# Overlapping two groups of a chunked recurrence so that their 64x64 matmuls share five runs between the full-array products

**Trace summary.** One profiled execution on the slowest core, in us unless ns is written; L12 is line 12 of the kernel. 1 busy time (PEld: TensorE's weight loads), 2 busy tenths in 40 slices (PEclk: granted clock), 3 DMA queues, 4 the chain that ended last, 5 costly groups with the idle time before them and its releaser, 6 DMA issues. The chain is left out here.

```text
span 1088.1 us, 29940 instructions; the slowest of 8 cores (1065.3 to 1088.1 us)
## 1 busy us (share of the span) xinstructions
PE 1013.1 (93%) x11184; PEld 771.8 (71%) x11184; DVE 594.7 (55%) x980; ACT 498.5 (46%) x793; POOL 271.3 (25%) x687
## 2 busy tenths in 40 slices
PE   7999899999799999999999999999889998879995
PEld 6777667778587777666766776666668776658784
DVE  4121455564363454555464645566764487478775
ACT  4111343444534435354444444444665455557663
POOL 0100100000024554555555455555510000000000
PEclk9999899999788888999999999999999999988887
DMA  8711711101243211222222222225894499489880
GB/s 221 172 39 39 179 39 39 40 1 40 62 106 72 51 26 35 41 44 41 44 47 44 47 44 46 44 56 132 285 270 138 136 330 315 145 247 314 258 286 19
DMA packets 142252, 123.37 MB, mean 113 GB/s; under 512 B 71536, under 2 KB 112256, under 8 KB 142112
## 3 DMA queue, kind: packets, MB, share of 16 engines
q1 hardware_dynamic: 122864, 109.60, 36.0%
q0 software_dynamic: 1920, 6.09, 2.7%
q10 hardware_dynamic: 17328, 5.77, 2.4%
HBM read 114.61 MB, written 6.83 MB: 112 GB/s over the span
## 5 line engine op out<-in xcount | busy, mean ns | idle before, releaser
L259 PE MATMUL PS<-x_high,high 128*128 128x512 f32 (+1 forms) x480 | 206.3, 430 | 2.5 <-DVE low L246 1.6
L261 PE MATMUL PS<-x_high,low 128*128 128x512 f32 (+1 forms) x480 | 184.6, 385 | 0.0
L260 PE MATMUL PS<-x_low,high 128*128 128x512 f32 (+1 forms) x480 | 184.4, 384 | 0.0
L246 DVE TENSOR_TENSOR low<-late_raw,high 128x1024 fp32r<-128x1024 f32 (+1 forms) x105 | 125.2, 1200 | 51.0 <-ACT high L240 49.5
L240 ACT CAST high<-late_raw 128x1024 fp32r<-128x1024 f32 (+1 forms) x105 | 107.5, 1032 | 46.8 <-PE PS L261 43.8
L2134 POOL TENSOR_TENSOR substitution_term<-blocks_inverted,blocks 64x15 f32<-64x15 f32 (+7 forms) x240 | 88.2, 368 | 116.5 <-DMA blocks<-maps_out 84.4
L259 PEld LDWEIGHTS PS<-x_high,high 128*128 128x128 f32 x480 | 94.2, 196 | 30.6 <-issue 10.1
L261 PEld LDWEIGHTS PS<-x_high,low 128*128 128x128 f32 x480 | 94.9, 198 | 17.4
L260 PEld LDWEIGHTS PS<-x_low,high 128*128 128x128 f32 x480 | 95.4, 199 | 8.5
L2136 POOL TENSOR_TENSOR blocks_inverted<-blocks_inverted,substitution_term 64x15 f32<-64x15 f32 (+7 forms) x240 | 89.9, 375 | 34.5 <-POOL substitution_term L2134 0.4
L246 DVE TENSOR_TENSOR low<-raw,high 128x1024 fp32r<-128x1024 f32 (+1 forms) x41 | 49.8, 1216 | 49.4 <-ACT high L240 49.3
(11 more groups left out here) (331 smaller groups left out, 2023.1 us busy)
## 6 DMA issues: line engine op xcount, KB each, us to landing
raw<-in_w_in SPq DMA_DIRECT2D x37, 512.0 KB, 4.8
late_raw<-in_w_ffn_in SPq DMA_DIRECT2D x25, 512.0 KB, 7.7
late_raw<-in_w_in SPq DMA_DIRECT2D x16, 512.0 KB, 12.5
late_raw<-in_w_ckv SPq DMA_DIRECT2D x15, 512.0 KB, 7.4
more_raw<-in_w_ffn_in SPq DMA_DIRECT2D x15, 512.0 KB, 7.7
late_raw<-in_w_ffn_out SPq DMA_DIRECT2D x15, 512.0 KB, 7.1
extra_raw<-in_w_in SPq DMA_DIRECT2D x13, 512.0 KB, 5.5
maps_out<-update_maps ACTq DMA_DIRECT2D x32, 128.0 KB, 2.6
```

The source lines that it names most:

```text
L246: self.nc.vector.tensor_tensor(low, self.view(self.raw, self.raw_of[n], shape), high, ALU.subtract).then_inc(self.lo_out, 1)
L259: mm(out, left[0], right[0], start=start, stop=False, skip_group_check=shared)
L260: mm(out, left[0], right[1], start=False, stop=False, skip_group_check=shared)
L261: return mm(out, left[1], right[0], start=False, stop=stop, skip_group_check=shared)
```

**Timings so far.**

- median time: 1072.51 us (1072.41 to 1119.27, 3 runs)
- profiled execution, slowest core: 1088.1 us (its cores: 1065.3 to 1088.1)
- TensorE busy: 1013.1 us, 93%
- VectorE busy: 594.7 us, 55%
- ScalarE busy: 498.5 us, 46%
- GpSimd busy: 271.3 us, 25%
- mean granted TensorE clock by core: 0.936 to 0.984

**Reference program.**

```python
# inside one layer: differential attention, this recurrence, gates, cross-attention, SwiGLU
w_log = -jax.nn.softplus(-(rw_w0[l] + jnp.tanh(rw_wd) @ rw_w2[l])) - 0.5
decay = jnp.exp(-jnp.exp(w_log))
a_ic = jax.nn.sigmoid(rw_a0[l] + rw_ad @ rw_a2[l])
kk = heads(kf * rw_k_k[l]); kk = kk / max(norm(kk), 1e-12)
y = _rwkv7_recurrence(r_h, heads(decay), k_h, v_h, -kk, kk * a_h)

def step(state, inp):                      # per token, 16 heads, state 64 x 64
    r_t, w_t, k_t, v_t, a_t, b_t = inp
    sa = einsum('bhvk,bhk->bhv', state, a_t)
    state = state * w_t[:, :, None, :] + sa[..., None] * b_t[:, :, None, :] + v_t[..., None] * k_t[:, :, None, :]
    return state, einsum('bhvk,bhk->bhv', state, r_t)
```

**Modification.** The order of the small steps is changed on TensorE, ScalarE and VectorE. `carries` and the two `news` steps of group n-1, which stood late in `group(n - 1)`, now follow `join16(n)` in `group(n)`; `turn_32` follows `join32` directly; the state steps 2 and 3 move down one run each; the loop runs one group longer. `join16` writes into free columns of `FRONT`, `turn_32` into free columns of `CHAIN`, and the norm sums into a bank of the projections, with the waits that follow from it. The projections of the decay and the rate (`lora_half`) are cut into 64x64 tiles instead of 64x128, and the copy of `TC32` moves from ScalarE to VectorE. The feature slots are placed to match. The diff, cut to its core:

```diff
...
         READ, YS = 2 * P - CHUNK, P
+        JOIN, TURN, OWN_MAPS = 3 * P, CHUNK, P
...
             def lora_half(i, half):
 
 
-                if half:
-                    pe.wait_ge(sig_ready, 4 * i + 2)
-                elif i >= 2:
+                if i or half:
+                    pe.wait_ge(sig_ready, 4 * i + 2 * half)
+                if half == 0 and i >= 2:
                     pe.wait_ge(up_in[i % 2], 32 * (i // 2))
                 for which in range(2):
-                    rows = slice(LORA * which, LORA * which + LORA)
-                    mm(PS[:, CHAIN + which, :], up[rows, i % 2, :], lora[rows, halves(half)], start=True,
-                       stop=True).then_inc(lora_mm, 1)
+                    for c in range(2):
+                        last = mm(PS[half_of(c), CHAIN + which, :], up[half_of(which), i % 2, half_of(c)],
+                                  lora[half_of(which), halves(half)], start=True, stop=True)
+                    last.then_inc(lora_mm, 1)
...
             def norm_half(i, half):
 
                 pe.wait_ge(k_squared, 2 * i + half + 1)
-                if half == 0:
-                    pe.wait_ge(sig_ready, 4 * i + 4)
-                else:
-                    pe.wait_ge(clamped, 2 * i + 1)
                 for h in range(2):
-                    last = mm(PS[half_of(h), CHAIN, :], m.c(C_HSUM)[half_of(h), half_of(h)], dirn[half_of(h), halves(half)],
-                              start=True, stop=True)
+                    last = mm(PS[half_of(h), F_BANK[half], :], m.c(C_HSUM)[half_of(h), half_of(h)],
+                              dirn[half_of(h), halves(half)], start=True, stop=True)
                 last.then_inc(ksum_mm, 1)
...
+            def decay_in(n):
+
+                i, half = (n + 1) // G + 1, (n + 1) % G
+                return (i, half) if i < PAIRS and half < 2 else None
+
+            def next_decay(n):
+
+                if decay_in(n) is not None:
+                    lora_half(*decay_in(n))
+
+            def decay_taken(n):
+
+                if decay_in(n) is not None:
+                    i, half = decay_in(n)
+                    pe.wait_ge(sig_ready, 4 * i + 2 * half + 2)
...
                     pe.wait_ge(carry_out, n - 1)
-                elif n == 1:
-                    pe.wait_ge(kv_out, 1)
+                if n:
+                    pe.wait_ge(x_out, 2 * n - 1)
+                if own_in(n - 1):
+                    pe.wait_ge(own_out, n // G + 1)
...
-                if n:
-                    pe.wait_ge(turn32_out, n)
-                else:
-                    pe.wait_ge(km_out, 1)
+                pe.wait_ge(km_out, n + 1)
...
                 pe.wait_ge(first_h, n + 1)
                 pe.wait_ge(bm_out, n // 2 + 1)
-                if n:
-                    pe.wait_ge(qw_out, n)
-                wait_beside_chain(n)
+                pe.wait_ge(kv_out, n + 1)
                 for l, cc, h, tk in tiles_of(n):
                     p = side(cc, h)
-                    last = mm(PS[half_of(cc), CHAIN + p, l * ODD:(l + 1) * ODD],
+                    last = mm(PS[half_of(cc), FRONT + p, JOIN + l * ODD:JOIN + (l + 1) * ODD],
...
                 pe.wait_ge(x_out, 2 * n + 1)
                 pe.wait_ge(first_c, n + 1)
+                if n:
+                    pe.wait_ge(qw_out, n)
+                decay_taken(n)
...
             def turn_32(n):
 
-                if n + 1 < GROUPS:
-                    pe.wait_ge(km_out, n + 2)
-                else:
-                    pe.wait_ge(carry_out, n)
                 for l, cc, h, tk in tiles_of(n):
                     p = side(cc, h)
-                    last = mm(PS[half_of(cc), FRONT + p, l * ODD:(l + 1) * ODD], TH[half_of(p), n % 2, cc, l, :],
+                    last = mm(PS[half_of(cc), CHAIN + p, TURN + l * ODD:TURN + (l + 1) * ODD], TH[half_of(p), n % 2, cc, l, :],
...
             def carries(n):
 
                 pe.wait_ge(qw_out, n + 1)
-                if n + 1 < GROUPS:
-                    pe.wait_ge(kv_out, n + 2)
-                else:
-                    pe.wait_ge(turn32_out, n + 1)
+                if n + 1 == GROUPS:
+                    pe.wait_ge(x_out, 2 * n + 2)
...
             def group(n):
 
                 maps = maps_in(n)
-                back, front, ahead = n >= 0, n + 1 < GROUPS, n + 1
-
-                def fill_slot(slot):
-                    fill(*place(ahead, slot))
-
-                own = back and n % G == G - 2
+                back, front, ahead = 0 <= n < GROUPS, n + 1 < GROUPS, n + 1
+
+                def fill_slots(*slots):
+                    for slot in slots:
+                        fill(*place(ahead, slot))
+
                 if back:
                     join16(n)
-                fill_slot(0)
-                if own:
+                if n >= 1:
+                    carries(n - 1)
+                if own_in(n):
                     own_maps_of(n // G)
-                    fill_slot(1)
-                elif front:
+                if n >= 1:
+                    news_of_values(n - 1)
+                    news_of_updates(n - 1)
+                    if n % G == 0:
+                        own_reads((n - 1) // G)
+                next_decay(n)
+                fill_slots(0, 1)
+                if front:
                     turn_front(ahead)
                 if back:
                     grow16(n)
-                if own:
-                    pe.wait_ge(own_out, n // G + 1)
-                    turn_front(ahead)
                 state_step(n - 1, 0)
-                if not own:
-                    fill_slot(1)
+                fill_slots(2)
                 if back:
                     join32(n)
+                    turn_32(n)
                 if front:
                     key_map(ahead)
                 state_step(n - 1, 1)
-                fill_slot(2)
-                if back:
-                    turn_32(n)
-                state_step(n - 1, 2)
-                fill_slot(3)
+                fill_slots(3)
+                if n == GROUPS:
+                    state_step(n - 1, 2)
+                    state_step(n - 1, 3)
+                    return
+                fill_slots(4)
                 if back:
                     grow32(n)
                 if front:
                     turn_a(ahead)
                 if maps is not None:
                     update_maps(maps, (FRONT, FRONT + 1))
-                state_step(n - 1, 3)
-                fill_slot(4)
+                state_step(n - 1, 2)
+                fill_slots(5, 6)
                 if back:
                     solve(n)
                 if front:
                     key_values(ahead, maps)
-                if back:
-                    news_of_values(n)
-                fill_slot(5)
-                fill_slot(6)
-                if front:
-                    beside_chain(n)
-                if back:
-                    carries(n)
-                    news_of_updates(n)
-                    if n % G == G - 1:
-                        own_reads(n // G)
-                fill_slot(7)
-                fill_slot(8)
+                state_step(n - 1, 3)
+                if (n + 1) // G + 1 < PAIRS and (n + 1) % G in (1, 2):
+                    norm_half((n + 1) // G + 1, (n + 1) % G - 1)
+                fill_slots(7, 8)
...
-                features_in(0)
+                features_in(0, 1)
                 if front:
                     for l in range(2):
                         act.wait_ge(tok_turned, 2 * ahead + l + 1)
                         a.copy(tok[:, ahead % 2, l, :, :].rearrange("p a n -> p (a n)"),
                                PS[:, FRONT + l, 0:3 * P]).then_inc(tok_out, 1)
-                features_in(1, 2)
-                if back:
-                    act.wait_ge(turn32_mm, n + 1)
-                    a.copy(TC32[:, :, :, 0:ODD], both(FRONT, 0, 2 * ODD).rearrange("p h (l n) -> p h l n", n=ODD)
-                           ).then_inc(turn32_out, 1)
-                features_in(3)
+                features_in(2, 3, 4)
...
-                    copy_y(n // G - 1)
-                features_in(4)
+                features_in(5, 6)
                 if back:
                     act.wait_ge(qw_mm, n + 1)
                     a.copy(QW[:, :, :, :].rearrange("p h l n -> p h (l n)"), both(CHAIN, 0, 2 * P)).then_inc(qw_out, 1)
                 if front:
                     act.wait_ge(kv_mm, ahead + 1)
                     a.copy(rhs[:, ahead % 2, :, :, CHUNK:2 * CHUNK], quads(both(FRONT, 0, P))).then_inc(kv_out, 1)
-                features_in(5, 6, 7, 8)
+                if n > 0 and n % G == 0:
+                    copy_y(n // G - 1)
+                features_in(7, 8)
...
+                if n >= 1:
+                    dve.wait_ge(carry_mm, n)
+                if own_in(n):
+                    dve.wait_ge(own_mm, n // G + 1)
                 if back:
                     dve.wait_ge(x_mm, 2 * n + 1)
                     join(0).then_inc(x_out, 1)
```

(133 more changed lines are left out.)

**Forecast.** TensorE was taken to bound the recurrence; 13.4 us for places, 1.4 for the decay projection and 3 for waits, less 4 for late features and split weights, made about 14 us saved: 1058.5 us, range 1050 to 1070.

**After the run.** About level: a run takes 0.44% less time than it did.

The changed kernel takes 1068.3 us (median of 20 executions; 1072.33 us before, also of 20), a ratio of 0.9956 with a 95% interval of 0.9936 to 0.9977: 4.7 us faster, where 14 us were forecast. The time lies inside the stated range, the gain is a third of the forecast.

The account below looks back on a forecast made before the run.

Parts of the forecast that it names:

- TensorE is the bound: In the recurrence TensorE is busy 49.49 of 50 us, so its time per group counts, not the chain's latency.
- A place costs 0.21 us: Small steps between full-array products cost two switches of about 0.10 us; two of seven such places per group go, saving 0.42 us.
- This price was carried over all 32 groups: Recurrence: 0.42 us per group for two places removed, over 32 groups, was to save 13.4 us.
- late features and split weights: Slots with long feature steps running late, and last groups waiting for split weights, were together to take off 4 us.
- 3 us less waiting on joined blocks and tokens: TensorE's waits on joined blocks and copied tokens, 1.9 us each, get more work in front; 3 us should go.
- 1.4 us for the decay projection in square tiles: Decay projection gets its neighbours' 64x64 tile shape: one switch of 0.1 us saved for each of 14, 1.4 us.
- The other side: At each group's head one VectorE queue serves join, carry and reads: 0.5 us in each of 32 groups, about 1075 us.

**Why the prediction was partly wrong.**

The main cause of the measured outcome: two places fewer per group, where small matmuls stand between full-array products, save 10 to 12 us in groups 0 to 26 of the recurrence (381.9 to 368.6 us with all else), and 5.1 us are given back in the last five groups (120.8 to 125.9 us), whose other work had been placed around the old order. Then the cores have come apart: in undisturbed executions the median core gains 11.2 us and the slowest, which is the metric, 6.9 us. Over all executions compared 4.7 us are measured, where 14 us were forecast. (The stretches are of one profiled execution of each kernel, in which the median core gained 9.1 us in the recurrence; the 11.2 us are of 16 and 11 executions.)

- **TensorE is the bound, so its time per group counts: right.** In the middle of the recurrence it is busy 49.49 of 50 us before and 48.81 after, and groups 0 to 26 became 13.3 us shorter.
- **A place costs 0.21 us: right.** With two places put back in every group, and the same products and steps, groups 0 to 26 took 12.4 us longer for 52 places, 0.24 us each, or 0.20 us without the 2 us by which stalls inside one step grew. The Trainium skill, "TensorEngine Tiling (Array Packing)", section "Key Properties", says that changing the tiling mode, unlike changing the tile, drains TensorE. By that, a small step next to another small step should be cheap and one between two full-array products dear; the trace agrees, with 0.23 to 0.26 us from one 64x64 step to the next and about 0.1 us more on either side of a full-array product.
- **This price was carried over all 32 groups: wrong for the last five.** The forecast took 13.4 us for 32 groups, which is 11.3 us for groups 0 to 26 and 2.1 us for the last five, and allowed 4 us for late features and split weights. Groups 0 to 26 gained 13.3 us with all terms together, and that this is almost 13.4 is chance. From group 27 on there is a loss of 5.1 us instead of a gain of 2.1: 7.2 us where 4 were allowed. The reason is group 27, where the fills turn from independent projections into steps of a chain over ScalarE and VectorE. Packed together, the fills and the copies moved to new slots met new waits: 2.5 us on a carry that VectorE made behind three long feature steps, 2.1 us on a square for which the step right in front had only just given the mean, 1.7 us on a copy that ScalarE made behind two splits of weights and behind a scaling that itself waited for VectorE. TensorE idles 8.2 us there instead of 2.7 us on core 1, and seven of eight cores then run 6.8 to 10.2 us at the lower clock, where three did for 3.4 to 6.8 us before. Putting the fills of the last five groups apart again left the stretch at 126.7 us. With the three unblocked instead (a split of weights moved behind the carry, the sums over the own tokens behind the next small steps, ScalarE's copies ahead of its splits), and nothing else changed, it fell to 122.0 us. That the kernel as a whole gained by it is not shown: it stood at 0.9918 (0.9875 to 0.9961) of the kernel before, and the changed kernel at 0.9956 (0.9936 to 0.9977).
- **3 us less waiting on joined blocks and tokens: wrong in one half.** The wait on the joined blocks went. The wait on the tokens rose, from 2.1 to 6.3 us on the slowest core of either profile: in six groups, the first of a pair each time, the key map waits 0.8 us, and 1.3 us in the very first group, because activations of the next pair's decay and keys now stand on ScalarE ahead of the copy.
- **1.4 us for the decay projection in square tiles: not tested alone.** From its start to that of the next instruction it takes 1.06 us before and 0.99 us after. The rest of the groups' gain beside the places, 1 to 3 us, holds this term and all waits together.
- **The other side, a new wait of 0.5 us at the head of every group: right in kind, in the last groups only.** It is the carry, 2.5 us in group 27 and 0.8 us once more on the slowest core; in groups 0 to 26 nothing of the sort stands at the head.
- **One core was taken for all: the step that was left out.** The forecast was a sum over one core, and the metric is the slowest of eight. The slowest stands 3.7 us above the median core before and 7.1 us after, so that 4.3 of 11.2 us never reach the metric. On the slowest core of the profile 7.6 us are stalls in the middle of a run of equal small matmuls, where before no core had over 1.5 us. TensorE starts again 2.3 to 2.6 us after the last instruction block began to arrive, in each of 16 such gaps, and where that block came 3.6 us or more ahead of the same step there was no stall. When the instruction stream was shifted by 32 matmuls, the stall that 10 of 16 cores had in one step of group 30 was gone on all 8 and others appeared elsewhere. That late instruction blocks cause them is shown by this. That they set the cores apart is strongly suggested: stalls and spans of the eight cores have a correlation of 0.97, and in the profiles of the other variants it is 0.4 to 0.85, with the lower clock in play as well. That they became more because the small matmuls now stand in longer runs is only argued: the kernel with two places put back in every group has them too (1.5 to 6.7 us per core), so it may be the place of the blocks in this stream rather than the length of the runs.

What stays open: how the 7.1 us divide between the stalls, the lower clock in the last groups, and the start of the recurrence, which differs by 8 us between cores (337.5 to 345.2 us; 341.9 to 347.4 us on the undisturbed cores of before); and why the gain of the slowest core falls from 6.9 us in undisturbed executions to 4.7 us over all that were compared.

**What to carry to other kernels.**

Count the places where the matmul's tile shape changes, not only the matmuls: here each cost 0.20 to 0.24 us, and gathering small steps of two iterations into fewer places won that back in the steady groups. When the steady groups of a pipelined loop are reordered, cost the groups where the work beside the loop changes as a stage of their own; here one such group lost 7.4 us, and in one profiled execution three local moves won back 3.9 of the 5.1 us that the last groups had lost. For a metric of the slowest core, look at all cores before and after: of 11.2 us on the median core, 4.3 stayed there.

**What was not expected of the hardware.**

- TensorE can stop for 0.5 to 3.5 us in the middle of equal matmuls that wait for no semaphore, when the next instruction block comes late. It started again 2.2 to 3.2 us after the block began to arrive, in 122 gaps of seven profiled executions. In the 5 us around the one shown above, weights filled 93.5% of the DMA engines' time.
- Waits and a lower clock came together: with the same waits, group 27 took 25.2 us on the core that kept its clock and 27.3 to 29.4 us on the others, with 6.8 to 10.2 us of it at 1.2 GHz.
- 32 matmuls of 64x64 by 64 into one bank and one tile took 7.1 us, all of it at 1.2 GHz, 0.21 us from one start to the next, where 1 us had been expected.
